# State-space outputs: the two products of the state matrix are both added on TensorE, with the sign on one operand

## What was changed

VectorE no longer subtracts. The operand `D2` of the second product is multiplied by -1 once, in the stage before. The second product goes to a buffer of its own, two of them in turn (the old one and a tile that is free there), and TensorE adds both products into the output: three f32 matmuls for each group in place of two. GpSimd itself now signals `e_ready`, and no longer waits for it.

```diff
+        minus = [etmp, row(sq[:, :, :]).rearrange("p (g i c) -> p g i c", i=CH, c=GC)]
...
                         pe.matmul(out, Tg[:, n % 2, g, :], uall[:, n, g * NCH:(g + 1) * NCH], start=True, stop=False)
-                        mm = pe.matmul(out, row(emat[:, n % 2, g, :, :]),
-                                       xpad[:, g, 0:NCH], start=False, stop=True)
+                        pe.matmul(out, row(emat[:, n % 2, g, :, :]), xpad[:, g, 0:NCH], start=False, stop=False)
+                        mm = pe.matmul(out, row(minus[n % 2][:, g, :, :]), xpad[:, g, 0:NCH], start=False, stop=True)
...
                 ve.tensor_scalar(row(Cm), row(Cm), nsgn[:, :], None, ALU.mult)
+                ve.tensor_scalar(row(D2), row(D2), -1.0, None, ALU.mult)
...
-                def state_matrices(n):
-
-                    ve.wait_ge(e_products, n + 1)
-                    e = emat[:, n % 2, :, :, :].rearrange("p g i c -> p (g i c)")
-                    ve.tensor_tensor(e, e, etmp.rearrange("p g i c -> p (g i c)"), ALU.subtract)
-                    ve.drain().then_inc(e_ready, 1)
-
...
                 for n in range(KT):
                     scanned(n)
-                    state_matrices(n)
                     turned_back(n)
...
                     if n >= 2:
                         po.wait_ge(y_mm, n - 1)
-                    if n:
-                        po.wait_ge(e_ready, n)
-                    products(n, emat[:, n % 2, :, :, :], etmp, AR, Cm, AI, D2, CH)
-                    po.drain().then_inc(e_products, 1)
+                    products(n, emat[:, n % 2, :, :, :], minus[n % 2], AR, Cm, AI, D2, CH)
+                    po.drain().then_inc(e_ready, 1)
```

More of the change, by code:

```diff
@@ L315, in build @@
         u_stored = [sem(f"u_stored{i}") for i in range(2)]
-        e_products = sem("e_products")
         ffz = parts_of(Z, 0, FT, SEQ)
```

## The computation

```python
def s5_mixer(h, w_in, log_dt, lam_re, lam_im, b_re, b_im, c_re, c_im, d_skip, w_glu):
    u = h @ w_in
    ...                                   # ab: discretised diagonal state matrix, bb: input matrix
    def chunk_step(carry, u_chunk):
        x_r0, x_i0 = carry
        bu_r = jnp.einsum("tbgc,gpc->tbgp", u_chunk, bb_r)
        bu_i = jnp.einsum("tbgc,gpc->tbgp", u_chunk, bb_i)
        pw_r, pw_i, s_r, s_i = lax.associative_scan(_ssm_combine, (a_r, a_i, bu_r, bu_i), axis=0)
        x_r = s_r + pw_r * x_r0 - pw_i * x_i0
        x_i = s_i + pw_r * x_i0 + pw_i * x_r0
        y = (jnp.einsum("tbgp,gcp->tbgc", x_r, cr) - jnp.einsum("tbgp,gcp->tbgc", x_i, ci))
        return (x_r[-1], x_i[-1]), y
    ...
    g = jax.nn.gelu(y + d_skip * u)
    val, gate = jnp.split(g @ w_glu, 2, axis=-1)
    return val * jax.nn.sigmoid(gate)
```

## Where the time went without the edit

| what | value |
| --- | --- |
| median of 3 runs (lowest to highest) | 2965.24 us (2963.65 to 2967.74) |
| span of the profiled execution | 2966.1 us |
| the state-space stage in it: first to last subtraction (line 2436) | 1663.7 to 1746.7 us |
| TensorE / VectorE / GpSimd / ScalarE busy, whole span | 89% / 66% / 57% / 28% |

### Its profile

How to read it: one execution, slowest core, us unless ns; L and a number is a source line. 1 busy time by engine, 2 the same in 40 slices (tenths; PEclk the granted TensorE clock), 3 DMA queues, 4 the chain that set the end, 5 groups by cost and what they waited for, 6 DMA issues and landing times.

```text
span 2966.1 us, 32442 instructions
## 1 busy us (share of the span) xinstructions
PE 2631.9 (89%) x9809; PEld 1213.2 (41%) x9809; DVE 1948.1 (66%) x3967; ACT 822.5 (28%) x1792; POOL 1676.7 (57%) x1024
## 2 busy tenths in 40 slices
PE   7989888888887888878787989999999988999999
PEld 3454333333333333333333774444444434444444
DVE  7947777777777777777878673566335685566523
ACT  2423222222222222222233551222112245222101
POOL 5544444444444444544445857777776641677776
PEclk9999999999999999999998979999999998999999
DMA  4259999999999999999962323233332310233322
GB/s 139 67 202 416 421 422 421 416 408 421 415 419 412 410 410 419 415 413 402 422 248 60 95 58 102 92 99 107 111 97 86 120 59 8 72 105 99 121 96 82
DMA packets 133098, 696.15 MB, mean 235 GB/s; under 512 B 29867, under 2 KB 31180, under 8 KB 67052
## 3 DMA queue, kind: packets, MB, share of 16 engines
q0 software_dynamic: 73728, 536.90, 43.9%
q1 hardware_dynamic: 59244, 157.74, 16.4%
HBM read 686.72 MB, written 7.86 MB: 234 GB/s over the span
## 4 chain that ended last, share of the span: by engine, by line
PE 31%; DMA 25%; POOLq 16%; DVE 14%; issue 8%; ACT 3%; DVEq 2%; POOL 1%; ACTq 0%; SPq 0%
DMA R<-expert_uv_dram,idx 25%; PE bank L555 19%; POOLq L2604 8%; PE bank L769 8%; POOLq L2602 7%; DVE R L2044 3%; DVE Z L2066 1%; POOL R L2629 1%; DVE xt L2328 1%; ACT Z L1336 1%; DVE R L1789 1%; PE bank L1090 1%; DVE R L2436 1%; DVE R L2056 0%; DVE ci L1990 0%
## 5 line engine op out<-in xcount | busy, mean ns | idle before, releaser
L769 PE MATMUL bank<-R,Z 128*128 128x512 f32 x2048 | 968.8, 618 | 231.7 <-ACT Z L1336 227.3
L2629 POOL DMA_INDIRECT R<-expert_uv_dram,idx x512 | 596.0, 1164 | 722.5 <-PE bank L769 671.4
L555 PE MATMUL bank<-R 128*128 128x512 f16 (+1 forms) x4320 | 955.3, 382 | 14.6 <-DVE R L1773 7.0
L2044 DVE SCALAR_TENSOR_TENSOR R<-R 128x1024 f32<-128x1024 f32 x512 | 622.8, 1222 | 198.6 <-DMA R<-expert_uv_dram,idx 196.1
L769 PEld LDWEIGHTS bank<-R,Z 128*128 128x128 f32 x2048 | 381.1, 195 | 802.7 <-issue 415.4
L2601 POOL TENSOR_TENSOR R<-wring,beat 128x1024 f16<-128x1024 f32 (+2 forms) x223 | 456.8, 2048 | 427.1 <-PE bank L555 379.7
L555 PEld LDWEIGHTS bank<-R 128*128 128x128 f16 (+1 forms) x4320 | 420.5, 98 | 547.8 <-issue 33.8
L2603 POOL TENSOR_TENSOR R<-wring,R 128x1024 bf16<-128x1024 f32 (+2 forms) x223 | 520.3, 2333 | 32.4 <-issue 0.3
L1336 ACT ACTIVATE Z<-consts,R 128x128 f32<-128x128 f32 x512 | 177.6, 394 | 321.7 <-DVE R L2056 321.7
L555 PE MATMUL bank<-Z,R 128*128 128x512 f16 x1104 | 239.9, 379 | 1.5 <-POOLq L2604 1.5
L1329 ACT ACTIVATE R<-R 128x2 f32<-128x2 f32 x256 | 52.1, 203 | 606.1 <-DVEq L2046 605.8
(11 more groups left out here) (356 smaller groups left out, 2467.5 us busy)
## 6 DMA issues: line engine op xcount, KB each, us to landing
wring<-up_dram SPq DMA_DIRECT2D x88, 512.0 KB, 3.5
wring<-down_dram SPq DMA_DIRECT2D x32, 704.0 KB, 4.0
wring<-ple_dram SPq DMA_DIRECT2D x16, 640.0 KB, 3.8
wring<-w_in_dram SPq DMA_DIRECT2D x18, 512.0 KB, 3.5
R<-expert_uv_dram,idx POOLq DMA_INDIRECT x512
wring<-glu_dram SPq DMA_DIRECT2D x16, 512.0 KB, 3.6
Z<-w_q_dram SPq DMA_DIRECT2D x11, 512.0 KB, 8.0
wring<-ple_a_dram SPq DMA_DIRECT2D x8, 640.0 KB, 6.0
```

What stands on the lines that cost most here:

```text
L555: mm = pe.matmul(bank[:, :], low(w) if i else w, low(v) if j else v, start=(start and c == 0 and p == 0), stop=(stop and c == n - 1 and p ...
L769: mm = pe.matmul(banks[2 * par + c][:, :], diag[:, k % 4, :], pairs[:, slot, 1, c * SEQ:(c + 1) * SEQ], start=(k == 0), stop=(k == TOPK - 1))
L2044: dot = ve.scalar_tensor_tensor(pairs[:, slot, 0, :], pairs[:, slot, 0, :], 1.0, ntok[:, T, :], ALU.mult, ALU.mult, accum_out=act[:, par, ...
L2629: po.indirect_dma_start(pairs[:, slot, :, :].rearrange("p a b -> p (a b)"), None, A["expert_uv"], bass.IndirectOffsetOnAxis(idx[:, n % 2, ...
```

## A guess before measuring

TensorE was to replace VectorE as the bound at about the same pace: about 1 us less at an unthrottled clock, about 7 us more with the same throttling; the middle, 4 us more, gave 2969 us, range 2959 to 2981.

## Timing with the edit

Run time went up by 0.92%.

The changed kernel takes 2993.05 us (median of 4 runs, 2990.78 to 2998.96) against 2966.49 us of the kernel before: a ratio of 1.0092, with a 95% interval of 1.008 to 1.0104. That is 26.6 us slower, outside the range that was given.

What follows compares the result with a forecast made beforehand.

Steps and rivals of the forecast that it cites:

- VectorE sets the pace; its 3.35 us are saved eight times and given back almost whole.: Mid-stage: VectorE's chain takes 11.57 us a block, 3.35 us of it subtraction; TensorE's added matmuls return nearly all the saving.
- At full clock TensorE needs 11.6 us a block, the pace that VectorE sets now, and the kernel takes about 1 us less.: Mid-stage, unthrottled: 9.8 us of TensorE work plus 1.78 us for eight added matmuls a block; about 1 us less overall.
- With the same throttling, about 7 us more.: Across the stage: with TensorE as the bound, the clock loss VectorE's chain partly covered is paid, about 7 us more.
- a constant 8.5 us: Over three blocks, some 8.5 us of full-speed TensorE work was lost to the lowered clock, 0.66 in one block.
- the middle between 1 us less and 7 us more: Whole kernel: the forecast taken between the unthrottled and equally throttled cases, 4 us more.
- At the end 1.3 us are saved and 1.8 us added.: Stage end: the last subtraction, some 1.3 us, leaves the chain; the last outputs take 1.8 us longer.
- The strongest way to end slower: the clock stays low, the added matmuls cost 3.5 us a block, 2982 us.: Through more of the stage, a low clock makes added matmuls cost 3.5 us a block: 2982 us; slower overall had chance 0.40.

## Afterwards

### Why the prediction was wrong

**The main cause.** The change puts 8 more f32 matmuls a block, 16 instructions of 0.11 us, on TensorE, which was already full in this stage: busy for 67.28 of 67.90 us over six blocks. They raise the block from 9.75 to 11.55 us at full clock, and TensorE now sets the pace alone. And while it works without a gap, its clock falls to 1.2 GHz in four of the six blocks in place of two, so that those blocks take 16.1 to 16.4 us; 20.6 us of full-speed time are lost in the six blocks, in place of 8.8 us. Leaving only the added matmuls out brought 2968.05 us, and a third matmul for each group in the kernel before, with nothing else changed, brought 2993.77 us. Keeping the added matmuls and widening the 16-column matmuls beside them to 128 columns, which kept the clock at 1.00 in five of the six blocks, brought 2971.33 us in place of 2993.05 us. Leaving out and widening are two ways to take the same loss away, and so they do not add up: of 26.6 us, 7.9 us remain between the two kernels if both have the wide matmuls. Why the narrow matmuls let the clock fall, and why two falls became four, is not shown.

**"VectorE sets the pace; its 3.35 us are saved eight times and given back almost whole."** This step failed. The chain of waits ran through VectorE, but it names the wait that ended last, and TensorE beside it had as little to spare. With the subtraction taken away and no matmul added, the kernel took 2968.05 us, 0.9997 of before (0.9988 to 1.0007): there was hardly anything to give back. A count of 88 instructions times 0.11 us is 9.8 us of a block of 11.57 us, and this looked like 1.8 us of slack; the falls of the clock, already in the trace, had used it up.

**"At full clock TensorE needs 11.6 us a block, the pace that VectorE sets now, and the kernel takes about 1 us less."** Borne out as far as a run shows it. With the clock at 1.00 the blocks took 11.54 to 11.55 us, and the changed kernel with both groups of matmuls widened took 2966.3 us, 0.9993 of before (0.9983 to 1.0002), which holds 1 us less as well as no change.

**"With the same throttling, about 7 us more."** This is the step that decided the miss: the term of the sum that was mis-sized, and the range with it. The loss to the clock was carried over as a constant 8.5 us. It was 8.8 us in the six blocks before and 20.6 us after. With 20.6 us in place of 8.5 us the same sum gives, as an estimate, some 19 us more, and the six blocks did take 20.96 us more. The clock is no constant of the stage: with the same count and order of instructions, wider matmuls alone brought it back to 1.00, so a change to what the engine is given to do can change the clock too. To take the middle between 1 us less and 7 us more was a guess; no row spoke for it.

**"At the end 1.3 us are saved and 1.8 us added."** The last stretch, from the last `chunk_inputs` to the next stage, went from 18.86 to 21.86 us, 3.0 us in place of 0.5 us. Its last outputs run at 0.43 us a pair, and at that pace sixteen instructions more are 3.4 us.

**"The strongest way to end slower: the clock stays low, the added matmuls cost 3.5 us a block, 2982 us."** The mechanism was named, but too cheaply, and its 2982 us lay outside the range, which ended at 2981 us. A fall slows all that TensorE does while it lasts, not only what was added: 16.4 us against 11.55 us is 4.9 us in each block that has one.

The Trainium skill, page "TensorE: Matmul & The Clock Gate", section "HAM oscillation — how this bites in real kernels", names pauses between matmuls as what brings the clock down. This trace agrees only in part: before the change one fall follows a pause of 4.87 us ahead of the last outputs, but the four falls in the middle of the changed stage have no pause ahead of them, and there the measurement decides.

### What to carry to other kernels

Before work is moved to TensorE, its slack is to be read in the stage itself, as busy time by stretch beside the granted clock, not from its instruction count at full clock nor from the chain of waits. A chain that ends on one engine can lie beside another that is just as full. Where a stage issues many small matmuls and the granted clock in it is below 1.00, it pays to try widening them at an unchanged count before a change is weighed: here it took 22 us off the changed kernel and 4 us off the kernel before.

### What the runs showed of the hardware

- The width of these f32 matmuls cost next to nothing: sixteen instructions with 128 stationary columns took 1.70 us from group to group with 16 moving columns, 1.73 us with 64 and 1.78 us with 128, all at full clock.
- The clock of TensorE fell in the middle of streams that had no gap, with 16- and 64-column f32 matmuls and transposes. Falls began 1.6 and 2.3 us after the last 16-column matmul group (1688.8 and 1705.9 us, after 1687.2 and 1703.6 us). In the trace of the changed kernel four such falls lasted some 10 us each. It did not always fall: with two matmuls for each group in the outputs and no subtraction, the same narrow groups ran without a gap at a granted clock of 1.00 from 1682.32 to 1711.59 us, three blocks.
- With either the 16-column or the 64-column groups at 128 columns, the granted clock was 1.00 in five blocks one after another; nothing else was changed in the count or order of the instructions.
- After a pause of TensorE ahead of the last outputs, 64-column matmuls stayed at 0.43 us a pair to their end (some 10 us after a pause of 2.82 us), while mostly 128-column ones were back at 0.22 us a pair 3.5 us after a pause of 2.85 us. With the outputs alone widened the clock stood at 1.00 in that stretch, after the same 2.85 us. Each is one trace.
